# Expert weights turned to bfloat16 in DRAM during attention, relocations issued by SyncE

## The diff under test

GpSimd's queue casts all expert weights from float32 to bfloat16, DRAM to DRAM, with 48 transfers issued in the block of the first attention; the expert stage loads the bfloat16 copies on SyncE straight into the tiles, without staging and casts, and its results leave through four buffers. The relocations go from ScalarE's queue to SyncE's, with the loads of x in between. The weights of the second projection are loaded by GpSimd at the start of the first attention, ahead of the conversion. To make room the ring of attention tiles goes from 8 to 6 and the mask moves into a tile that is free then. (The paths for an overflow of slots are changed alike and do not run.)

```diff
-RING = 8
+RING = 6
+    wgb_d = nc.dram_tensor("wg_scratch", [16, 1024, 512], BF16).ap()
+    wub_d = nc.dram_tensor("wu_scratch", [16, 1024, 512], BF16).ap()
+    wdb_d = nc.dram_tensor("wd_scratch", [16, 512, 1024], BF16).ap()
...
+        turned16 = [sem(es, "turned16_%d" % i) for i in range(16)]
...
                         @block.sync
+                            def fetch(n):
+                                if n >= 3:
+                                    e.wait_ge(hb_ok, n - 2)
+                                e.dma_start(out=xt[n % 3], in_=x_rows(n)).then_inc(x_in[n % 3], 16)
+                            def relocate(k):
...
+                                e.wait_ge(roped, 2 * k + 2)
...
+                                            e.dma_start(out=dst, in_=rot[k % 2][half][q:q + 32, :]).then_inc(moved[k % 2], 16)
...
+                            for blk in range(8):
+                                ahead = blk + 1 < 8
+                                trig(blk)
+                                mine = [k for k in range(NJOB) if jobs[k][0] == blk]
+                                if ahead:
+                                    for n in range(4 * blk + 4, 4 * blk + 7):
+                                        fetch(n)
+                                relocate(mine[0])
+                                if ahead:
+                                    fetch(4 * blk + 7)
+                                for k in mine[1:]:
+                                    relocate(k)
...
                         @block.scalar
-                                for k in range(NJOB):
-                                    if jobs[k][0] == blk:
-                                        relocate(k)
...
-                    maskd = sb(at, "maskd", [128, 2, 1024], BF16)
+                    maskd = spare[:, 0:1024].bitcast(BF16).rearrange("p (a b) -> p a b", a=2)
...
                         @block.gpsimd
+                            e.dma_start(out=wKf[:], in_=w_cols(w_in[:, 2048:2560])).then_inc(wf_in[0], 16)
+                            e.dma_start(out=wVf, in_=w_cols(w_in[:, 2560:3072])).then_inc(wf_in[1], 16)
+                            e.dma_start(out=wQf, in_=w_cols(w_in[:, 1536:2048])).then_inc(wf_in[2], 16)
                             e.memset(zer, 0.0).then_inc(zeroed, 1)
                             e.wait_ge(zeroed, 1)
                             for n in range(NSLOT // 128):
                                 e.dma_start(out=xs_d[n * 128:(n + 1) * 128, :], in_=zer).then_inc(xs_clear, 16)
+                            for ex in range(NEXP):
+                                for dst, src in ((wgb_d, wg_d), (wub_d, wu_d), (wdb_d, wd_d)):
+                                    e.dma_start(out=dst[ex].rearrange("(p a) n -> p (a n)", p=128),
+                                                in_=src[ex].rearrange("(p a) n -> p (a n)", p=128)).then_inc(turned16[ex], 16)
                             e.wait_ge(xs_clear, 16 * (NSLOT // 128))
...
-                stg = [sb(c2, "stg%d" % i, [128, 1024], F32) for i in range(3)]
...
-                ysb = [sb(c2, "ysb%d" % i, [128, 1024], F32) for i in range(2)]
+                ysb = [sb(c2, "ysb%d" % i, [128, 1024], F32) for i in range(4)]
...
-                def cast_v(e, s, ex, ks, gu_each, dn_each):
...
-                def cast_a(e, s, ex, ks, gu_each, dn_each):
...
+                def sp_weights(e, s, ex, gu_each, dn_each):
+                    b2 = ex % 2
+                    e.wait_ge(turned16[ex], 48)
+                    if ex >= 2:
+                        e.wait_ge(s["gated"], gu_each * (ex - 1))
+                    e.dma_start(out=wgb[b2][:], in_=w_cols(wgb_d[ex])).then_inc(s["wg_in"][b2], 16)
+                    e.dma_start(out=wub[b2][:], in_=w_cols(wub_d[ex])).then_inc(s["wu_in"][b2], 16)
+                    if ex >= 2:
+                        e.wait_ge(s["downed"], dn_each * (ex - 1))
+                    e.dma_start(out=wdb[b2][:], in_=w_cols(wdb_d[ex])).then_inc(s["wd_in"][b2], 16)
```

More of the change, by code:

```diff
@@ L248, in _, with trig @@
                         def _(e):
[L249 to L259, removed]
+                            def fetch(n):
+                                if n >= 3:
+                                    e.wait_ge(hb_ok, n - 2)
+                                e.dma_start(out=xt[n % 3], in_=x_rows(n)).then_inc(x_in[n % 3], 16)
+                            def trig(blk):
                                 if blk >= 1:
@@ L263, in _ @@
                                 e.dma_start(out=sn[:], in_=sin_d[:, blk * 512:(blk + 1) * 512]).then_inc(trig_in, 16)
-                                if blk + 1 < 8:
-                                    fetch(blk + 1)
+                            def relocate(k):
+                                blk, kind, p = jobs[k]
+                                e.wait_ge(roped, 2 * k + 2)
+                                for h in range(2):
+                                    for z in range(2):
+                                        for half in range(2):
+                                            at = 64 * z + 32 * half
+                                            dst = (KT[at:at + 32, 2 * p + h, blk * 512:(blk + 1) * 512] if kind == "K"
+                                                   else QT[at:at + 32, 2 * p + h, (blk // 2) * 512:(blk // 2 + 1) * 512])
+                                            q = 32 * (2 * h + z)
+                                            e.dma_start(out=dst, in_=rot[k % 2][half][q:q + 32, :]).then_inc(moved[k % 2], 16)
+                            e.dma_start(out=identb[:], in_=identb_d).then_inc(idb_in, 16)
+                            fetch(0)
+                            e.dma_start(out=gb, in_=g_attn.broadcast_to([128, 1024])).then_inc(gb_in, 16)
+                            fetch(1)
+                            fetch(2)
+                            e.dma_start(out=bfb[:], in_=bfor.broadcast_to([128, 8])).then_inc(bf_in, 16)
+                            fetch(3)
+                            for blk in range(8):
[10 more added lines that the diff above has]
+                                    relocate(k)
+                            e.wait_ge(moved[0], 16 * 8 * (NJOB // 2))
+                            e.wait_ge(moved[1], 16 * 8 * (NJOB // 2))
                         @block.scalar
@@ L277, in squares @@
                                              scale=1.0 / 1024, bias=EPS).then_inc(rooted, 1)
-                            def relocate(k):
-                                blk, kind, p = jobs[k]
-                                e.wait_ge(roped, 2 * k + 2)
-                                for h in range(2):
-                                    for z in range(2):
-                                        for half in range(2):
-                                            at = 64 * z + 32 * half
-                                            dst = (KT[at:at + 32, 2 * p + h, blk * 512:(blk + 1) * 512] if kind == "K"
-                                                   else QT[at:at + 32, 2 * p + h, (blk // 2) * 512:(blk // 2 + 1) * 512])
-                                            q = 32 * (2 * h + z)
-                                            e.dma_start(out=dst, in_=rot[k % 2][half][q:q + 32, :]).then_inc(moved[k % 2], 16)
                             def keep_v(n):
@@ L303, in _ @@
                                     keep_v(4 * blk + tt)
-                                for k in range(NJOB):
-                                    if jobs[k][0] == blk:
-                                        relocate(k)
-                            e.wait_ge(moved[0], 16 * 8 * (NJOB // 2))
-                            e.wait_ge(moved[1], 16 * 8 * (NJOB // 2))
                         @block.vector
@@ L423, in _ @@
                                             half_of(job_no[(blk, "Q", p)], half)
+                wKf = sb(ph, "wKf", [128, 8, 512], BF16)
+                wVf = Otok[:, 8:16, 512:1024]
+                wQf = Otok[:, 0:8, 512:1024]
+                wf_in = [sem(ph, "wf_in%d" % i) for i in range(3)]
                 with ExitStack() as at:
                     PT = sb(at, "PT", [128, RING, 1024], BF16)
-                    maskd = sb(at, "maskd", [128, 2, 1024], BF16)
                     spare = eb[:].rearrange("p a b c -> p (a b c)")
-                    zer = spare[:, 0:512].bitcast(BF16)
-                    lamt = spare[:, 512:768]
-                    lj = spare[:, 768:832]
+                    maskd = spare[:, 0:1024].bitcast(BF16).rearrange("p (a b) -> p a b", a=2)
+                    zer = spare[:, 1024:1536].bitcast(BF16)
+                    lamt = spare[:, 1536:1792]
+                    lj = spare[:, 1792:1856]
                     ls = sb(at, "ls", [128, 2], F32)
@@ L437, in build @@
                     rr = sb(at, "rr", [128, 4], F32)
-                    A1 = [spare[:, 1024 + 128 * q:1152 + 128 * q] for q in range(2)]
-                    oc = [spare[:, 1280 + 128 * q:1408 + 128 * q] for q in range(2)]
```

(86 more changed lines are left out.)

## The program it belongs to

```python
h = _rmsnorm(x, norm_attn_g[l])
proj = h @ w_in[l]
q_d, k_d, v_d, q_f, k_f, v_f, f_logit = jnp.split(proj, splits, axis=-1)
q_d = _rope(..., cos, sin); k_d = _rope(..., cos, sin)
o_d = _diff_attention(q_d[0], q_d[1], k_d[0], k_d[1], v_d, lam)
...
o_f = _forgetting_attention(to_heads(q_f), to_heads(k_f), to_heads(v_f), cum_logf)
x = x + jnp.concatenate([o_d, o_f], axis=-1) @ w_out[l]
hm = _rmsnorm(x, norm_ffn_g[l]).reshape(B * S, D)
y = _hier_moe(hm, ...)          # 16 experts, 1024 -> 512 -> 1024, two for each token
x = x + y.reshape(B, S, D)
return _rmsnorm(x, norm_final_g)

def _hier_moe(...):
    ...
    for e in range(N_EXPERTS):
        a = jax.nn.silu(h @ w_gate[e]) * (h @ w_up[e])
        y = y + combine[:, e:e + 1].astype(h.dtype) * (a @ w_down[e])
```

## The kernel as it stood

| | |
|---|---|
| Median of 3 runs | 2060.59 us (2036.88 to 2105.99) |
| The profiled execution | 2061.48 us, span 2059.8 us on the slowest core |
| Busy, share of the span | TensorE 68%, VectorE 41%, ScalarE 43%, GpSimd 12% |
| Projections, 200 to 300 us | TensorE busy 56.84 us of 100, granted clock 0.80, DMA share 0.29 |
| First attention, 500 to 600 us | TensorE 88.06, ScalarE 86.40, clock 0.95, DMA share 0.01 |
| Second attention, 900 to 1000 us | TensorE 79.75, ScalarE 95.48, clock 0.95, DMA share 0.01 |
| Experts, 1500 to 1600 us | TensorE 72.56, VectorE 32.17, ScalarE 29.16, clock 0.84, DMA share 0.84 |
| Experts, 1800 to 1900 us | TensorE 78.23, VectorE 34.56, ScalarE 31.16, clock 0.85, DMA share 0.86 |

### Profiler output for the unedited kernel

How to read it: one execution, slowest core, us unless ns; L and a number is a source line. 1 busy time by engine, 2 the same in 40 slices (tenths; PEclk the granted TensorE clock), 3 DMA queues, 4 the chain that set the end, 5 groups by cost and what they waited for, 6 DMA issues and landing times. The chain is left out here.

```text
span 2059.8 us, 33757 instructions; the slowest of 8 cores (2016.4 to 2059.8 us)
## 1 busy us (share of the span) xinstructions
PE 1408.2 (68%) x11678; PEld 779.4 (38%) x11678; DVE 841.1 (41%) x1875; ACT 877.6 (43%) x1104; POOL 256.6 (12%) x333
## 2 busy tenths in 40 slices
PE   4666648898796997878849766037777768777400
PEld 2333325565463444444425555013333333333100
DVE  3344526556554116556613322113332333333274
ACT  2121218797791128999964211013322222233102
POOL 1222134000000000000000111511111011111240
PEclk9878879998998999999989655568988878888755
DMA  7323338000004000000033000368988878788474
GB/s 165 123 82 106 93 102 278 2 2 2 2 2 65 1 1 12 2 2 2 2 80 114 30 0 1 148 224 265 279 254 257 257 254 274 256 272 286 156 261 163
DMA packets 103371, 251.03 MB, mean 122 GB/s; under 512 B 14752, under 2 KB 27808, under 8 KB 103200
## 3 DMA queue, kind: packets, MB, share of 16 engines
q1 hardware_dynamic: 59040, 141.80, 22.4%
q0 software_dynamic: 34944, 100.70, 15.5%
q10 hardware_dynamic: 9216, 6.30, 1.1%
HBM read 183.76 MB, written 67.11 MB: 122 GB/s over the span
## 5 line engine op out<-in xcount | busy, mean ns | idle before, releaser
L159 ACT ACTIVATE s_PT<-pair 128x1024 bf16<-128x1024 f32 x288 | 268.1, 1095 | 47.3 <-PE pair L177 46.9
L177 PE MATMUL pair<-s_QT,s_KT 64*128 64x256 bf16 x2304 | 237.8, 283 | 66.1 <-ACT s_PTf L159 44.5
L159 ACT ACTIVATE s_PTf<-pair 128x1024 bf16<-128x1024 f32 x288 | 267.0, 1110 | 8.2 <-PE pair L177 5.2
L548 PE MATMUL bank<-s_V,s_PT 128*128 128x129 bf16 x2304 | 190.0, 228 | 37.6 <-DVE s_PT L168 35.3
L135 PE MATMUL bank<-s_wdb,s_aT 128*128 128x512 bf16 x512 | 161.2, 472 | 79.4 <-DVE s_ysb L1258 75.8
L548 PEld LDWEIGHTS bank<-s_V,s_PT 128*128 128x128 bf16 x2304 | 138.5, 101 | 103.2 <-issue 103.2
L135 PE MATMUL pair<-s_xgT,s_wgb 128*128 128x512 bf16 x512 | 126.4, 391 | 17.4 <-ACT s_wub L1151 16.3
L789 PE MATMUL bank<-s_Vp,s_PTf 128*128 128x65 bf16 x2304 | 125.4, 198 | 8.3 <-DVE s_PTf L168 7.3
L177 PEld LDWEIGHTS pair<-s_QT,s_KT 64*128 64x128 bf16 x2304 | 80.6, 95 | 128.1 <-issue 97.2
L1280 PE MATMUL bank<-s_identb,s_xg 128*128 128x128 bf16 x512 | 46.3, 260 | 114.0 <-DMA s_xg<-xs_scratch 59.4
L135 PE MATMUL pair<-s_xgT,s_wub 128*128 128x512 bf16 x512 | 121.4, 380 | 0.0
(11 more groups left out here) (188 smaller groups left out, 2029.1 us busy)
## 6 DMA issues: line engine op xcount, KB each, us to landing
s_stg<-wg SPq DMA_DIRECT2D x64, 512.0 KB, 8.2
s_stg<-wu SPq DMA_DIRECT2D x64, 512.0 KB, 5.6
s_stg<-wd SPq DMA_DIRECT2D x64, 512.0 KB, 5.9
ys_scratch<-s_ysb POOLq DMA_DIRECT2D x64, 512.0 KB, 7.2
s_Otok<-xb SPq DMA_DIRECT2D x32, 512.0 KB, 7.7
xs_scratch<-s_eb POOLq DMA_DIRECT2D x64, 256.0 KB, 10.5
s_xg<-xs_scratch POOLq DMA_DIRECT2D x64, 256.0 KB, 9.2
s_xc<-xb SPq DMA_DIRECT2D x16, 512.0 KB, 3.8
```

The costliest lines, as they stand in the source:

```text
L159: e.activation(out=PT[:, g % RING, :], in_=pairs[g % 2][:, :], func=AF.Exp, scale=0.125).then_inc(s["powered"], 1)
L177: mm = e.matmul(out=banks[2 * (g % 2) + z][:, k * 256:(k + 1) * 256], lhsT=KT[64 * z:64 * z + 64, st["d"], kb * 128:(kb + 1) * 128], rhs=Q ...
L548: mm = e.matmul(out=banks[4 + 2 * (u % 2) + z][:, q * 129:(q + 1) * 129], lhsT=PT[:, g % RING, at0:at0 + 128], rhs=V[:, st["kb"] + k, st[" ...
```

## On the chip

Change in run time: +6.2%.

The kernel became slower: 2180.72 us (2178.9 to 2181.96) against 2059.88 us, ratio 1.0625 (95% interval 1.0539 to 1.0712). The prediction was 1975 us, range 1895 to 2080. The ratio goes by the fast runs alone: of the four before, one of 2105.99 us is more than 1.5% above the fastest and is left out.

A forecast was written before the change was run, and what follows sets the result against it. The prediction held that two stages decide: the experts, where TensorE sets the pace but waits for VectorE, and the projections. Sum: 2060 - 105 (expert waits) - 10 (earlier first expert) + 30 (projections) = 1975 us, range 1895 to 2080.

The forecast's parts named there:

- The conversion was to fit inside the two attentions: Weight conversion on GpSimd's queue: reads 100.7 MB, about 360 us, from about 410 to 770, long before the experts.
- The slower outcome that the prediction named: End of first attention: GpSimd still issuing into a full queue, block's end waits some 120 us, about 2095 us; slower 0.22.
- 280 GB/s was taken from two casting loads: Conversion's rate: two casting loads read 4.2 MB in about 15 us, so 100.7 MB needs about 360 us.
- That the attention would not feel it: Attention stages: the forecast sum holds no term for the conversion slowing them.
- The projections were to lose 30 us: Projection stage: loads of x queue behind relocations on SyncE, about 6 and 3 us later; seven blocks, about +30 us.
- a term that no row carried: Projection stage: less GpSimd stalling on full rotation buffers gives some time back; no separate size stated.
- The experts were to gain 115 us: Expert stage: about 105 us of TensorE's waits for VectorE go; first expert starts some 10 us earlier.

## Looking back

### Why the prediction was wrong

The forecast was 1975 us, and the kernel took 2181 us. The main cause is the conversion of the weights in DRAM: it cost the first attention 208 us (91 of slower work and 117 of waiting behind it), where the prediction gave it no cost at all, and this with 84 us in the projections was more than the 181 us that the expert stage gained. With one expert's weights converted in place of 16, that copy loaded by all experts and nothing else changed, the kernel took 1972.8 us.

**The conversion was to fit inside the two attentions: this step failed, in its place and in its size.** The prediction let the transfers run on from one attention into the next. But GpSimd ends its block with a drain that waits until its transfers have landed, and the other engines wait for GpSimd: TensorE ended at 803 us, the last packet at 923, the next block began at 928. When half of the weights were converted in each attention, the wait behind the first fell from 125 to 8 us, and the kernel took 2090.6 us. The slower outcome that the prediction named, GpSimd held at the block's end for some 120 us, had the size but not the cause: it spoke of a GpSimd that is still issuing into a full queue, and GpSimd had issued everything by 445 us.

The size: 280 GB/s was taken from two casting loads that read DRAM and write on the chip, which gives 360 us for 100.7 MB. The conversion writes 50.3 MB to DRAM as well, and two neighbouring cores do it together. It took from 459.0 to 922.6 us, 151 MB in 464 us or 326 GB/s for each core; a core whose neighbour had not yet begun wrote 197 GB/s, and with both at it 110. At 197 GB/s the 50.3 MB would take 255 us, an estimate, and land inside the attention.

The Trainium skill, page "HBM Reference", section "Specifications (TRN2)", gives about 716 GB/s for the DRAM of two cores, about 358 GB/s for each when both stream. The trace agrees within a tenth, with its 326 GB/s of reads and writes together; by the page's figure the conversion would take about 420 us, an estimate.

**That the attention would not feel it: this step was not even taken, and it cost 91 us.** The attention itself moves almost nothing (a DMA share of 0.01), so the DMA engines seemed free. But instructions come over DMA engines too: 23 loads of 16 KB on an instruction queue in 345 us of this stage. During the conversion TensorE stood 68.5 us in 18 stalls of up to 6 us that end with no wait the trace shows, and such a load ran in or within a microsecond of each of the 18. Its mean clock over the stage fell from 0.92 to 0.83, so that the same matmuls took 305 us in place of 277. With one expert's weights converted there were no such stalls from 460 us on, and the attention took 329 us in place of 420. Packets of the conversion wrote 32 KB each and held a DMA engine for 4.7 us. With the same conversion written in rows of 1 and 2 KB the attention took 380 us, not 329 (the kernel took 2206.6 us, since the conversion ended no sooner). So the packets' length is some of it; what else delays the instructions under full DMA engines stays open.

The Trainium skill, page "DMA: Bandwidth & Descriptors", section "SWDGE vs HWDGE vs iDMA", calls the packet the boundary at which a DMA engine changes between its queues, preferably at most 4096 bytes. The run with short rows agrees with it in part: the stalls shrank from 68.5 to 42.9 us.

**The projections were to lose 30 us: right in sign, too small.** SyncE was to issue the relocations ahead of loads of x, so that TensorE waits for a tile. The way was as told: the fourth load of a block stands behind the first relocations (forecast 6 us of waiting, 6.3 measured), the first load of the next block behind the last ones (forecast 3 us more, 4.7 measured at a block with four jobs). Seven blocks of that are over 60 us, and the sum itself failed in a term that no row carried: GpSimd, less held up by the relocations, was to give about half of it back. GpSimd's waits for them did go (21.3 us before, none after), but none of TensorE's listed waits in this stage was for GpSimd, and nothing came back. The stage grew by 84 us, of which TensorE's wait for the normalised tile made 65 (from 75.3 to 140.7 us); with the relocations back on ScalarE the wait was 75.9 us and the kernel 2096.3 us.

**The experts were to gain 115 us: right, too small by 66.** TensorE's waits went as forecast and further: 76 us for VectorE's copy into the store buffers to 1 us, 55 us for its copy of the turned tokens to 10, 16 us for the first weights to none. What the sum left out is the clock: with those gaps gone TensorE's granted clock was 1.00 (2.4 GHz) from 1700 to 2000 us, where it had been 0.81 to 0.85, and matmuls and transposes took 377 us in place of 429.

### What to carry to other kernels

A transfer that is started early on GpSimd's queue is not free until the block that started it has ended: size it against that block, by bytes read and written in DRAM and with the neighbouring core at the same work. An attention that moves no data still fetches its instructions, so "the DMA engines are idle there" does not mean that filling them costs nothing. When issues are moved to another queue, look at what stands behind them there; loads that other work waits for must not follow transfers that wait for that work.

### What the runs showed of the hardware that was not expected

GpSimd's drain at the end of a block lasted 457.3 us behind 48 converting transfers that it had issued, 221.3 and 213.6 us behind 24, and 17.1 us behind 3. While the conversion filled the DMA engines TensorE stood in 18 stalls of up to 6 us, 68.5 us in all, each with a load of instructions in or beside it, in a stage whose own transfers are nothing. Two neighbouring cores slow each other's conversion: 197 GB/s written while one converts, 110 each while both do. And with 512 or 1024 rows in a transfer in place of 32, GpSimd stood 45.1 us between two issues, and was done issuing only at 799 us.
